# Hybrid decoder step on one core: transpose banks, the issuer of value loads, and the order of expert chunks

## Chip, core and metric

One NeuronCore of a Trainium2 chip runs the kernel. The metric is device time in microseconds (us). Engines are named as in the profile: PE (TensorE), DVE (VectorE), ACT (ScalarE), POOL (GpSimd) and SP (SyncE, which here only issues transfers). All data is 32-bit float.

## What is computed

Two decoder layers over 256 prompt tokens and a sample group of 8 sequences with 4 tokens each, 288 rows of width 1024. Cut to what matters:

```python
for layer in range(2):
    qa, ka, va, qb, kb, vb = split(x @ w_in[layer])            # 8 heads of 64 in each of the mixers a and b
    oa = dilated_mixture(qa, ka, va)      # prompt: causal; sample: window cache of 1024 keys, by stride
    ob = stick_breaking(qb, kb, vb)       # prompt: causal; sample: cache of 8 pages of 128 keys by page_table
    x  = layer_norm(ALPHA * x + concat(rms_norm(oa), rms_norm(ob)) @ w_o[layer])
    if layer == 0: f = (silu(x @ w_gate) * (x @ w_up)) @ w_down                      # 2816 columns
    else:          f = sum(gate[e] * swiglu(x, we_gate[e], we_up[e], we_down[e])     # top 2 of 8 experts,
                           for e in range(8))                                        # 3584 columns each
    x  = layer_norm(ALPHA * x + f)
# outputs: x, and the new key and value rows and shifted window buffers of both layers
```

## The kernel before

The program is written engine by engine, with semaphores between them. A layer runs: projections; attention; the merge with `w_o`; the feed-forward part (dense in layer 0, experts in layer 1).

**Attention.** Its order is written out once, in `attention_order` (line 190), and PE, ACT and DVE each walk the same list `ORDER`. There are four phases of 13 units: phases 0 and 1 take the cached keys of sequences 0 to 3 and 4 to 7, phases 2 and 3 their cached values. A unit is 1 MB in one of nine positions (`POSITIONS`) of the ring buffer. A key unit (`key_unit`, line 916) is four transpose units of four 128x128 transposes each (`transpose_unit`, line 798; its instructions appear as L803 in the profile), each copied out of its bank by ACT (`copy_unit`, line 1204, L1206), and then the scores of the key unit before it (`keys_scored`, L903). Transposes alternate between banks 0 and 1: unit u waits until unit u - 2 has been copied. A value unit (`value_unit`, L959) is four products.

The 16 heads of the prompt are strewn among these units at the places in `HEAD_PLACES`. A head has a score step (`head_scores`, L867 and L868), then a mask (`mask`, L1478), exponentials on ACT and weights on DVE (`head_weights`, L1502), and a step "probs" (`head_values`, line 871): three transposes of the weights, a wait for ACT's copy of them, three products with the values (L881 to L883), and DVE's copy of the outputs (`take`, L1522, L1523 or L1525). Where a "probs" and a "score" have the same place, "probs" comes first, and the score of the next head waits for that output copy, because scores and outputs share bank 6 (`bank6_free`, line 854). Heads 0 to 7 are of the stick-breaking kind with long weights on DVE; heads 8 to 15 are of the softmax kind. "weigh" is the work on the weights of the sample group (L1543 to L1551), "turn" transposes them, "select" sums the outputs of the sample group.

**Loads.** SP issues, in program order: the projections' weights, then the 26 key units (line 639; a "half" is four pages, each found by a page number read from on-chip memory with `page_numbers`, line 561), then both halves of `w_o`, and so on. POOL issues the 26 value units (line 767), each with four page numbers read on POOL, and in their midst 16 small stores of new window rows (L782). `position_free` (line 583) makes the issuer wait until the unit nine places earlier has been used.

**Experts.** Eight experts are taken in four pairs, a heavy one with two or three blocks of 64 tokens (the last pair: one) and a light one with one block. An expert has 7 chunks of 512 columns; `chunks_of` (line 248) groups them in stages 0-1, 2-3, 4-5 and 6, so three double chunks come first and one single chunk last, and the two experts of a pair take turns by stage. For each block and stage: gate product "G" (L1111), up product "U" (L1111), transposes "T" (L1102) and down product "D" (L1122); after the last stage a scatter (L1129) adds into the output. Each chunk is three loads of 2 MB (gate, up, down), which SP issues in the order of the stages (`expert_load`, L690) into a ring of seven slots (`NSLOT`); a load waits until the load seven places earlier has been used. The loads of the first stage of expert 0 (all loads ahead of the first one of stage step 1, line 715) go out before the routing plan is known; SP then waits for the plan (line 721).

Of the kernel before, what the change touches and what calls it, by code (L numbers as in the profile page):

```python
# [57 lines left out]
SWA_TILES = 5  # L58
# [131 lines left out]
def attention_order():  # L190

    steps = []
    for phase in range(4):
        g = phase % GROUPS
        for n in range(NU):
            if phase == 1 and n == NU - 3:
                steps += [("turn", 0, 0), ("turn", 0, 1)]
            steps.append(("key", g, n) if phase < 2 else ("value", g, n))
            for kind in ("probs", "score"):
                steps += [(kind, h) for h, at in enumerate(HEAD_PLACES[kind]) if at == (phase, n)]  # L200
            if phase in (1, 2) and n == 0:
                steps.append(("weigh", phase - 1))
# [6 lines left out]
    return steps  # L209
# [38 lines left out]
def chunks_of(p):  # L248
    return [c for c in (2 * p, 2 * p + 1) if c < MOE_CHUNKS]
# [84 lines left out]
def hybrid_decode_step(nc, ins, outs):  # L334
    y_p, y_s, sbk_p, sbv_p, sbk_s, sbv_s, swk_p, swv_p, swk_s, swv_s = outs
    ctx = ExitStack()
    with ctx:
# [147 lines left out]
        for L in range(LAYERS):  # L485
            for name, n in ((("x", 6),) if L == 0 else ()) + (("k", 6), ("att", ATT_UNITS),
                                                              ("merge", 6), ("mix", 6)) + ((("ffn", 6),) if L == 0 else ()):
                tp_at[L, name] = u
                u += n
        loads = [0] * NSLOT  # L490

# [108 lines left out]
        def _(sp):  # L600
# [31 lines left out]
            for L in range(LAYERS):  # L632
# [5 lines left out]

                for n in range(2 * NU):
# [13 lines left out]
                sp.wait_ge(d_scored, SCORES * (L + 1))  # L653
                load(names[L, "wo", 0])
# [4 lines left out]
                sp.wait_ge(d_o, OUTS * (L + 1))  # L659
                sp.wait_ge(tp_full, tp_at[L, "merge"])  # L660
# [80 lines left out]
        def _(pool):  # L741
# [13 lines left out]
            for L in range(LAYERS):  # L755
# [11 lines left out]
                for n in range(2 * NU, UNITS):  # L767
                    g, k = divmod(n - 2 * NU, NU)
                    m, c = VALUE_UNITS[k]
                    dst, loaded = att[L]["units"][n % POSITIONS], value_unit_in[n % POSITIONS]  # L770
                    numbers = page_numbers(pool, [PAGES * (GSEQ * g + s) + c for s in range(GSEQ)]) if m else []
                    position_free(pool, L, n)
                    if m:
                        load_pages(pool, L, dst, "cache_sb_v", loaded, numbers)
                    elif c < SWA_TILES - 1:
                        pool.dma_start(dst, window_rows(L, "cache_swa_v", g, "near")[:, c]).then_inc(loaded, 16)
                    else:
                        load_far(pool, L, dst, "cache_swa_v", g, loaded)
                    if n == 3 * NU:
# [1047 lines left out]
```

## Time and profile before

| | us |
|---|---|
| median of 3 runs | 2231.55 |
| lowest, highest | 2222.41, 2233.89 |
| profiled execution, its time | 2232.54 |
| profiled execution, its span | 2230.8 |
| PE busy in the span | 1960.8 (88%) |
| DVE, ACT, POOL busy | 681.1, 305.3, 135.2 |
| mean granted clock of PE | 0.921 |

The span runs from the first to the last recorded instruction. A line Lnnn is a line of the program; transposes in all stages have the line of their helper. The granted clock is given as a share of full speed. The attention of layer 0 lies between about 113 and 335 us, that of layer 1 between 763 and 985 us, the experts between about 1050 and 2205 us. An idle time in a timeline is put down to the instruction whose end released the engine.

### The profile page before, as it was taken

Reading aid. Unit: us, or ns where it says so; the run is one execution under the profiler, and the core shown is the slowest. Engines: PE = TensorE matmul, PEld = TensorE weight load, DVE = VectorE, ACT = ScalarE, POOL = GpSimd, SP = SyncE. Lnnn points to the kernel's source line nnn. Section 1 sums busy time; section 2 is a strip of 40 time slices with the busy share of each in tenths; the row PEclk is TensorE's granted clock in tenths of the full one; section 3 lists DMA queues with packets and bytes.
Section 4 is the critical chain, followed back from the end, with each engine's and each line's share of the span. In section 5 each row is a group of like instructions: output and inputs, shape, how many; then the busy total and the mean of one; then the engine's idle time right before and its main releaser. Section 6 shows DMA issues by size and latency. Waiting matters only on the chain.

```text
span 2230.8 us, 23850 instructions
## 1 busy us (share of the span) xinstructions
PE 1960.8 (88%) x9394; PEld 895.3 (40%) x9394; DVE 681.1 (31%) x1058; ACT 305.3 (14%) x661; POOL 135.2 (6%) x248
## 2 busy tenths in 40 slices
PE   8988777999989988778899999999998899979783
PEld 5555323777446454234233342233342233423231
DVE  0144533343031354424412123121223212131114
ACT  0055212000000255130000010000000000000000
POOL 0002520000000003500000000000000000000000
PEclk9999878999999999668799998999998899989997
DMA  9376967799985567855389895587495589999992
GB/s 321 109 257 216 274 195 273 294 367 383 353 312 174 202 216 235 268 189 187 114 327 346 329 393 189 193 314 290 183 377 219 218 330 386 361 336 356 395 393 79
DMA packets 227251, 610.83 MB, mean 274 GB/s; under 512 B 13506, under 2 KB 16578, under 8 KB 224066
## 3 DMA queue, kind: packets, MB, share of 16 engines
q1 hardware_dynamic: 207298, 483.17, 59.6%
q0 software_dynamic: 19840, 126.11, 16.4%
q8 instruction: 77, 1.26, 0.2%
q14 instruction: 36, 0.29, 0.0%
HBM read 603.33 MB, written 72.74 MB: 303 GB/s over the span
## 4 chain that ended last, share of the span: by engine, by line
PE 79%; DVE 8%; ACT 4%; DMA 4%; issue 3%; SPq 2%; DVEq 0%; ACTq 0%
PE psum L1111 25%; PE psum L1122 12%; PE psum L1025 8%; PE psum L803 5%; PE psum L838 5%; DMA ring<-in_we_up 4%; PE psum L1042 3%; PE psum L840 3%; PE psum L1002 3%; PE psum L1129 2%; PE psum L903 2%; SPq L690 2%; PE psum L959 2%; ACT ring L1206 2%; PE psum L1089 2%
## 5 line engine op out<-in xcount | busy, mean ns | idle before, releaser
L1111 PE MATMUL psum<-ring,kv_or_h 128*64 128x512 f32 (+1 forms) x3072 | 602.9, 552 | 24.1 <-DMA ring<-in_we_up 12.4
L1111 PEld LDWEIGHTS psum<-ring,kv_or_h 128*64 128x64 f32 x3072 | 225.2, 140 | 395.7 <-issue 367.2
L1122 PE MATMUL psum<-ring,kv_or_h 128*64 128x512 f32 x1344 | 308.9, 615 | 15.5 <-ACT kv_or_h L1369 12.1
L1730 DVE TENSOR_SCALAR q_or_o<-q_or_o 128x512 f32<-128x512 f32 (+1 forms) x48 | 18.9, 394 | 604.6 <-ACT q_or_o L1362 604.6
L1122 PEld LDWEIGHTS psum<-ring,kv_or_h 128*64 128x64 f32 x1344 | 96.9, 142 | 205.4 <-issue 183.8
L803 PE MATMUL psum<-ident,ring 128*128 128x128 f32 (+1 forms) x952 | 143.9, 292 | 35.1 <-ACT ring L1206 27.2
L1025 PE MATMUL psum<-xT,ring 128*128 128x288 f32 x704 | 173.1, 410 | 0.4 <-ACT xT L1217 0.4
L803 PEld LDWEIGHTS psum<-ident,ring 128*128 128x128 f32 (+1 forms) x952 | 106.0, 146 | 111.2 <-issue 43.1
L1025 PEld LDWEIGHTS psum<-xT,ring 128*128 128x128 f32 x704 | 135.1, 192 | 38.1 <-ACT xT L1217 0.5
L1206 ACT COPY ring<-psum 128x512 f32<-128x512 f32 (+1 forms) x240 | 127.8, 572 | 119.0 <-PE psum L803 118.2
L1731 DVE RECIPROCAL q_or_o<-q_or_o 128x512 f32<-128x512 f32 (+1 forms) x48 | 141.7, 2953 | 1.7
L838 PE MATMUL psum<-ring,xT 128*128 128x512 f32 x256 | 111.1, 593 | 0.0
L1362 ACT ACTIVATE q_or_o<-psum 128x512 f32<-128x512 f32 (+1 forms) x48 | 26.1, 545 | 453.0 <-PE psum L1111 453.0
L568 POOL DMA_DIRECT2D ring<-in_cache_sb_v x128 | 69.2, 540 | 234.0 <-PE psum L803 188.8
L1764 DVE SCALAR_TENSOR_TENSOR o_or_acc<-psum,prompt_tab,o_or_acc 128x512 f32<-128x512 f32 (+1 forms) x72 | 50.6, 742 | 95.2 <-PE psum L1129 95.2
L1042 PE MATMUL psum<-ring,kv_or_h 128*128 128x512 f32 x176 | 77.9, 597 | 0.6 <-DVE kv_or_h L1625 0.6
L1369 ACT COPY kv_or_h<-psum 128x512 f32<-128x512 f32 (+1 forms) x48 | 25.6, 533 | 379.5 <-PE psum L1102 379.5
L1755 DVE TENSOR_TENSOR xT<-xT,psum 128x512 f32<-128x512 f32 (+1 forms) x48 | 29.8, 621 | 147.2 <-PE psum L1111 147.2
L838 PEld LDWEIGHTS psum<-ring,xT 128*128 128x128 f32 x256 | 48.5, 190 | 60.5 <-issue 60.0
L840 PE MATMUL psum<-xT,ring 128*128 128x288 f32 x256 | 67.2, 426 | 1.3 <-DMA ring<-in_w_in 1.0
L1002 PE MATMUL psum<-ring,q_or_o 128*128 128x512 f32 x128 | 59.8, 631 | 1.8 <-ACT q_or_o L1220 1.8
L903 PE MATMUL psum<-ring 128*32 128x512 f32 (+1 forms) x512 | 58.5, 555 | 0.0
(223 smaller groups left out, 1349.1 us busy)
## 6 DMA issues: line engine op xcount, KB each, us to landing
ring<-in_we_gate SPq DMA_DIRECT2D x56, 2048.0 KB, 12.8
ring<-in_we_up SPq DMA_DIRECT2D x56, 2048.0 KB, 15.8
ring<-in_we_down SPq DMA_DIRECT2D x56, 2048.0 KB, 15.9
ring<-in_cache_sb_k SPq DMA_DIRECT2D x128, 256.0 KB, 3.5
ring<-in_cache_sb_v POOLq DMA_DIRECT2D x128, 256.0 KB, 3.7
out<-in_cache_swa_k POOLq DMA_DIRECT2D x16, 2040.0 KB, 11.4
out<-in_cache_swa_v POOLq DMA_DIRECT2D x16, 2040.0 KB, 11.4
ring<-in_w_in SPq DMA_DIRECT2D x12, 2048.0 KB, 20.3
```

Of the source, the lines that this page charges most:

```text
L568: eng.dma_start(dst[:, j, :], cache[bass.ds(page, 1), :, :].rearrange("o p f -> (o p) f"))\
L803: last = pe.transpose(o, src, ident[0:src.shape[0], 0:src.shape[0]])
L838: last = pe.matmul(b, xTv[:, k, n * P:n * P + P], w[:, k, :], start=k == 0, stop=k == KD - 1)
L840: last = pe.matmul(b[:, 0:TOK], w[:, k, n * P:(n + 1) * P], xTv[:, k, :], start=k == 0, stop=k == KD - 1)
L903: last = pe.matmul(out, A["qblk"][g][:, m, a, s, :], keys, start=s == 0, stop=s == GSEQ - 1)
L1002: last = pe.matmul(b, qT[:, k, t * P:t * P + P], w[:, k, :], start=k == 0, stop=k == KD - 1)
L1025: last = pe.matmul(bank(2 + 2 * (f % 2) + a)[:, 0:TOK], w[:, k, j * P:(j + 1) * P], xTv[:, k, :], start=k == 0, stop=k == KD - 1)
L1042: last = pe.matmul(bank(2 + 2 * t + h)[0:ROWS[t], :], hT[:, f, t * P:t * P + ROWS[t]], w[:, f % FPC, h * CH:(h + 1) * CH], start=f == 0, s ...
L1111: last = pe.matmul(b[BT * h:BT * h + BT, 0:width], x[:, k % FPC, k // FPC, :], moving, start=k == 0, stop=k == KD - 1)
L1122: last = pe.matmul(b[BT * h:BT * h + BT, :], hT_of[:, j, half, :], f[:, h * CH:(h + 1) * CH], start=first and half == 0 and j == 0, stop=f ...
L1206: act.copy(dst, src(bank(u % 2))).then_inc(tp_free, 1)
L1731: steps.did(v.reciprocal(r, r))
```

## The change

- **Order.** The step "probs" keeps the three transposes; the product with the values becomes a step "sum" of its own, placed right after the next key or value unit (the last one at the end of the list). DVE's output copy moves with "sum". A score waits for the output copies of the "sum" steps ahead of it.
- **Banks.** Key transposes (and the projections' key transposes, "k") rotate over banks 0, 1 and 7; all others use 0 or 1, whichever the unit before did not use. A unit waits for the last unit in the same bank.
- **Issuer.** The value units are begun by SP behind the key units. The 32 page numbers of the first four sequences are read at the start of a layer's attention and held; those of the other four are read unit by unit. The first load of `w_o` stands behind the first value unit of phase 3. SP waits for the last head product before it loads the norm's gains. POOL keeps the window stores, which now come right behind its other stores.
- **Experts.** `chunks_of` groups the chunks in stages 0, 1-2, 3-4 and 5-6.

```diff
 def attention_order():
-    steps = []
+    steps, turned = [], None
...
             steps.append(("key", g, n) if phase < 2 else ("value", g, n))
+            if turned is not None:
+                steps.append(("sum", turned))
+                turned = None
             for kind in ("probs", "score"):
-                steps += [(kind, h) for h, at in enumerate(HEAD_PLACES[kind]) if at == (phase, n)]
+                heads = [h for h, at in enumerate(HEAD_PLACES[kind]) if at == (phase, n)]
+                steps += [(kind, h) for h in heads]
+                if kind == "probs" and heads:
+                    turned = heads[0]
...
-    return steps
+    return steps + [("sum", turned)]
...
+TP_BANK = {}
+for _step in ORDER:
+    for _x in range(2 + _step[2] if _step[0] == "turn" else UNITS_OF.get(_step[0], 0)):
+        _u = UNIT_AT[_step] + _x
+        _k = sum(y[0] == "key" for y in ORDER[:ORDER.index(_step)])
+        TP_BANK[_u] = (0, 1, 7)[(4 * _k + _x) % 3] if _step[0] == "key" else None
+for _u in range(ATT_UNITS):
+    if TP_BANK[_u] is None:
+        TP_BANK[_u] = next(b for b in (0, 1) if b != TP_BANK.get(_u - 1))
...
 def chunks_of(p):
-    return [c for c in (2 * p, 2 * p + 1) if c < MOE_CHUNKS]
+    return [c for c in (2 * p - 1, 2 * p) if c >= 0]
...
+                held = page_numbers(sp, range(PAGES * GSEQ))
                 for n in range(2 * NU):
...
-                        numbers = page_numbers(sp, range(first, first + PAGES // 2))
+                        numbers = page_numbers(sp, range(first, first + PAGES // 2)) if g else held[first:first + PAGES // 2]
...
-                sp.wait_ge(d_scored, SCORES * (L + 1))
-                load(names[L, "wo", 0])
+                for n in range(2 * NU, UNITS):
+                    g, k = divmod(n - 2 * NU, NU)
+                    m, c = VALUE_UNITS[k]
+                    dst, loaded = att[L]["units"][n % POSITIONS], value_unit_in[n % POSITIONS]
+                    numbers = []
+                    if m:
+                        numbers = page_numbers(sp, [PAGES * (GSEQ + s) + c for s in range(GSEQ)]) if g else held[c::PAGES]
+                    position_free(sp, L, n)
...
+                    if n == 3 * NU:
+                        sp.wait_ge(d_scored, SCORES * (L + 1))
+                        load(names[L, "wo", 0])
...
                 sp.wait_ge(d_o, OUTS * (L + 1))
+                sp.wait_ge(pv_done, 2 * HEADS * (L + 1))
...
-                for n in range(2 * NU, UNITS):
...
             def transpose_unit(u, parts, dst):
-                if u >= 2:
-                    pe.wait_ge(tp_free, u - 1)
-                for o, src in zip(dst(bank(u % 2)), parts):
+                if tp_before[u] is not None:
+                    pe.wait_ge(tp_free, tp_before[u] + 1)
+                for o, src in zip(dst(tp(u)), parts):
...
-                    bank6_free(n, before("probs", ("score", n)))
+                    bank6_free(n, before("sum", ("score", n)))
...
+                def head_sum(n):
+                    m, h = HEAD_ORDER[n]
+                    pe.wait_ge(tp_free, units + UNIT_AT["probs", n] + 1)
+                    bank6_free(before("score", ("sum", n)), n)
                     o = bank(6)[:, 384:512]
...
-                    elif step[0] == "probs":
+                    elif step[0] == "sum":
                         take(step[1])
```

## Rows read from the trace of the kernel before

**Rows 1.** windows by stage: window, length, busy (PE, PEld, DVE, ACT, POOL), clock, DMA share, GB/s.

```profile
113.60:169.90 56.30, 49.01 (x371) 30.87 (x371) 25.87 (x65) 31.79 (x59) 1.86 (x4) 0.97 0.77 256
...
228.20:281.00 52.80, 37.27 (x230) 15.49 (x231) 33.86 (x54) 11.05 (x27) 28.36 (x52) 0.77 0.91 274
281.00:330.00 49.00, 38.82 (x207) 15.55 (x207) 15.38 (x45) 9.29 (x31) 9.49 (x16) 0.78 0.71 208
...
932.30:982.00 49.70, 41.30 (x202) 15.10 (x202) 14.91 (x43) 9.29 (x31) 9.52 (x16) 0.71 0.61 195
```

**Rows 2.** windows of the last pair of experts: its start and the rest.

```profile
1980.00:1988.00 8.00, 8.00 (x30) 2.51 (x30) 1.40 (x2) 0.00 (x0) 0.00 (x0) 0.74 0.39 144
...
2008.00:2016.00 8.00, 8.00 (x32) 2.54 (x30) 0.00 (x0) 0.00 (x0) 0.00 (x0) 0.78 0.56 222
...
2030.00:2184.00 154.00, 121.62 (x586) 47.93 (x586) 26.83 (x25) 7.05 (x13) 0.00 (x0) 0.94 1.04 392
```

**Rows 3.** PE timeline, key stage: start, us, line, operation, count [idle before <- releaser].

```profile
137.16 1.15 PE L803 MATMUL psum<-ident,ring 128*128 128x128 f32 x8 [0.29 <-ACT ring L1206]
...
145.48 1.15 PE L803 MATMUL psum<-ident,ring 128*128 128x128 f32 x8 [0.84 <-ACT ring L1206]
```

**Rows 4.** ACT timeline, key stage: copies of two transpose units.

```profile
137.85 1.08 ACT L1206 COPY ring<-psum 128x512 f32<-128x512 f32 x2 [0.26 <-PE psum L803]
```

**Rows 5.** PE waits, 113.6 to 169.9: us in total, times, longest.

```profile
PE psum L803 <- ACT ring L1206: 5.3, 11, 0.8
```

**Rows 6.** PE timeline around the score of head 6.

```profile
226.79 0.43 PE L881 MATMUL psum<-kv_or_h,ring 128*128 128x64 f32 x2 [0.62 <-ACT ring L1206]
...
228.14 0.46 PE L867 MATMUL psum<-k_or_ln,q_or_o 64*128 64x128 f32 x2 [0.47 <-DVE o_or_acc L1525]
```

**Rows 7.** PE waits, 183.9 to 228.2.

```profile
PE psum L803 <- ACT ring L1206: 3.2, 9, 0.8
```

**Rows 8.** DVE timeline, phase 2: the output copy of head 6.

```profile
251.15 0.29 DVE L1525 COPY o_or_acc<-psum 128x128 f32<-128x128 f32 x1
```

**Rows 9.** PE timeline, phase 2 to the first unit of phase 3.

```profile
260.05 0.55 PE L803 MATMUL psum<-ident,ring 128*128 128x128 f32 x3 [2.19 <-DVE ring L1513]
...
268.87 0.55 PE L803 MATMUL psum<-ident,ring 128*128 128x128 f32 x3
...
271.58 0.46 PE L867 MATMUL psum<-k_or_ln,q_or_o 64*128 64x128 f32 x2 [0.66 <-DVE o_or_acc L1523]
...
281.00 3.58 PE L959 MATMUL psum<-ring,sb_probT 128*32 128x512 f32 x16 [1.52 <-issue]
```

**Rows 10.** PE waits, 281 to 330.

```profile
PE psum L881 <- ACT ring L1206: 4.4, 7, 0.6
PE psum L867 <- DVE o_or_acc L1523: 4.0, 6, 0.7
```

**Rows 11.** issue timelines of SP (layers 0 and 1) and POOL.

```profile
46.74 0.43 SPq L650 DMA_DIRECT2D ring<-in_cache_swa_k  x1
49.83 6.27 SPq L568 DMA_DIRECT2D ring<-in_cache_sb_k  x8
95.04 0.34 SPq L650 DMA_DIRECT2D ring<-in_cache_swa_k  x1
...
685.64 6.29 SPq L568 DMA_DIRECT2D ring<-in_cache_sb_k  x8
744.49 0.34 SPq L650 DMA_DIRECT2D ring<-in_cache_swa_k  x1
...
282.91 2.30 POOL L568 DMA_DIRECT2D ring<-in_cache_sb_v  x4 [2.26 <-issue]
```

**Rows 12.** SP timeline, first expert loads behind the plan.

```profile
1067.42 34.63 SPq L690 DMA_DIRECT2D ring<-in_we_gate  x2
```

**Rows 13.** PE timeline, last expert, single chunk.

```profile
2179.76 3.67 PE L1111 MATMUL psum<-ring,kv_or_h 128*64 128x256 f32 x32 [1.69 <-DMA ring<-in_we_up]
```

**Rows 14.** PE timeline, layer 1, transposes at the lower clock.

```profile
879.52 1.97 PE L803 MATMUL psum<-ident,ring 128*128 128x128 f32 x8 [0.63 <-ACT ring L1206]
```

More of the change, by code:

```diff
@@ L489, in hybrid_decode_step, with tp @@
                 u += n
+        tp_bank = []
+        for u0, name in sorted((u0, name) for (_, name), u0 in tp_at.items()):
+            if name == "att":
+                tp_bank += [TP_BANK[x] for x in range(ATT_UNITS)]
+            else:
+                tp_bank += [(0, 1, 7)[x % 3] if name == "k" else x % 2 for x in range(6)]
+        tp_before = [next((y for y in reversed(range(x)) if tp_bank[y] == tp_bank[x]), None) for x in range(len(tp_bank))]
         loads = [0] * NSLOT
+        def tp(u):
+            return bank(tp_bank[u])
         def slot_view(s, k=KD):
@@ L652, in _ @@
                         load_pages(sp, L, dst, "cache_sb_k", loaded, numbers)
-                sp.wait_ge(d_scored, SCORES * (L + 1))
-                load(names[L, "wo", 0])
+                for n in range(2 * NU, UNITS):
[6 more added lines that the diff above has]
+                    position_free(sp, L, n)
+                    if m:
+                        load_pages(sp, L, dst, "cache_sb_v", loaded, numbers)
+                    elif c < SWA_TILES - 1:
+                        sp.dma_start(dst, window_rows(L, "cache_swa_v", g, "near")[:, c]).then_inc(loaded, 16)
+                    else:
+                        load_far(sp, L, dst, "cache_swa_v", g, loaded)
+                    if n == 3 * NU:
+                        sp.wait_ge(d_scored, SCORES * (L + 1))
+                        load(names[L, "wo", 0])
                 last = max(n for n in range(UNITS) if n % POSITIONS < 2)
@@ L766, in _ @@
                             .then_inc(stored_kv, 16)
-                for n in range(2 * NU, UNITS):
[L768 to L779, printed above, removed]
-                        for w, out in enumerate((swk_s, swv_s)):
-                            for b in range(NS):
-                                pool.dma_start(out[L, b, PAST - DEC:PAST].rearrange("t h d -> t (h d)"),
-                                               kv[DEC * b:DEC * b + DEC, 2, w, :]).then_inc(stored_win, 16)
+                for w, out in enumerate((swk_s, swv_s)):
+                    for b in range(NS):
+                        pool.dma_start(out[L, b, PAST - DEC:PAST].rearrange("t h d -> t (h d)"),
+                                       kv[DEC * b:DEC * b + DEC, 2, w, :]).then_inc(stored_win, 16)
                 if L == 0:
@@ L979, in _ @@
                         head_values(step[1])
+                    elif step[0] == "sum":
+                        head_sum(step[1])
                     elif step[0] == "key":
@@ L1205, in copy_unit @@
                 act.wait_ge(tp_full, u + 1)
-                act.copy(dst, src(bank(u % 2))).then_inc(tp_free, 1)
+                act.copy(dst, src(tp(u))).then_inc(tp_free, 1)
             def to_feature(u, dst, gains=None):
@@ L1212, in to_feature @@
                         n = u + 2 * t + g
-                        src = bank(n % 2)[:, 0:4 * r].rearrange("p (j r) -> p j r", j=4)
+                        src = tp(n)[:, 0:4 * r].rearrange("p (j r) -> p j r", j=4)
                         out = dst[:, 4 * g:4 * g + 4, t * P:t * P + r]
@@ L1300, in _ @@
                             act.wait_ge(tp_full, u + 2)
-                            b = bank((u + 1) % 2)
+                            b = tp(u + 1)
                             act.copy(weight_tiles(swa_probT, 4, 1), of_rows(b[:, 0:P]))
@@ L1575, in _ @@
                         head_weights(step[1])
-                    elif step[0] == "probs":
+                    elif step[0] == "sum":
                         take(step[1])
```

3 lines of the change are left out of this document (removed).

## Prediction

> **What bounds the kernel now.** The profiled execution took 2232.54 us (span 2230.8), 1 us over the median of the three runs shown, so I make the sum against it and change nothing for the difference. I read three views: the windows by stage, to see where TensorE (PE) stands idle; PE's waits and its timeline in those stages, to see what ends each stall; and the SP and POOL issue rows with the expert-stage windows, to see whether loads can follow. PE is the bound nearly everywhere. The stages where it is not are the two attention stages: the first half of phase 0 has PE busy 49.01 of 56.30 us, and the two value phases 37.27 of 52.80 and 38.82 of 49.00 us, at a granted clock of 0.77 and 0.78 against 0.97 in the key stage [rows 1]. Layer 1's last stage looks the same (41.30 of 49.70 at 0.71 [rows 1]), so I work out layer 0 and double it. The last pair of experts is bound by loads: DMA share 1.04 at 392 GB/s [rows 2].
>
> **Key transposes over three banks.** Of the four units of a key unit the third waits for the first unit's copy: 0.29 us, and 0.84 us where a head's exponential stands ahead of the copies on ACT [rows 3]. A copy takes half of 1.08 us, 0.54 [rows 4], as long as a unit of transposes (half of 1.15 [rows 3]). With a third bank the third unit starts at once and the fourth finds the first copy done, so 0.29 goes to 0 and 0.84 to about 0.30. ACT is next: four copies are 2.2 us of a key unit of about 3.4, so it does not become the bound. Until score 4, 5.3 us of such waits stand in the list [rows 5]; four of them keep 0.3 and about 0.2 remains after each of three probability units, which leaves 3.5 us of gain.
>
> **Head sums one step later.** Today PE waits 0.62 us for ACT's copy between a head's transposes and its product [rows 6]; three heads in that stretch give 1.8 us. Until score 4 the gain is 3.5 + 1.8 = 5.3 us. From score 4 to the second key unit of phase 1, DVE's weights and ACT's exponentials set the pace, so I count nothing there, and -0.3 us for the sum that moves behind the key unit. From there to score 6: 3.2 us of copy waits [rows 7] less 0.3, one head 0.4, and score 6 itself: it starts at 228.14; the product ahead of it starts at 226.79 after 0.62 us of waiting, so the transposes had ended at 226.17 [rows 6], and with no product and no output copy between them score 6 starts 2.0 us sooner. Together 5.3 us.
>
> From score 6 to score 7 the path is DVE alone, up to the output copy at 251.15 for which score 7 waits [rows 8]. DVE takes its steps in order, and output copy 5 (0.29 us, as that row) now stands behind the weights of head 6: -0.3 us. From head 7's transposes at 260.05 to head 8's at 268.87 [rows 9] the two waits around the product go, 0.62 and 0.47 as in [rows 6]: 1.1 us. Score 9 now follows head 8's transposes after 0.55 us where it took 2.71 (268.87 to 271.58 [rows 9]): 2.2 us, and the turn behind it and the first value unit at 281.00 move with it. Phase 2 gives 3.0 us.
>
> **Phase 3** is the largest term and the least certain. Waits for copies are 4.4 us (7) and for output copies 4.0 us (6) [rows 10]; both go, 8.4 us, less 0.8 for the sum of head 8 that moves in: 7.6 us if the clock stays as it is. If it stays high, the busy 38.82 us at 0.78 shrink to some 30 us (38.82 x 0.78), to which come about 0.5 us in each of six sums (a sum waits until the next head's scores are masked) and 3 us for the last selection: 36 us, a gain of 13 less 0.8, so 12. The key stage keeps 0.97 while PE idles 7.3 of 56.3 us, 13% [rows 1]; phase 3 would idle 6 of 36, near that row. I take 11 and keep 7.6 and 14 as ends. At its end the last sum stands behind the selection, but the squares on ACT were held by that selection's adds on DVE anyway; I take 0, with -2 as the bad end.
>
> The layer's sum is 5.3 - 0.3 + 5.3 + 3.0 + 11 = 24.3 us. Two layers give 48.6; layer 1's windows are slightly longer, so I take 50, with 38 and 66 as ends.
>
> **Value units begun by SP.** POOL spends 2.26 us on four page numbers and 2.30 us on four issues for each unit [rows 11]. SP's four number reads take 2.7 us (from the end of the issue at 46.74 to 49.83) and eight issues with four reads between them 6.27 us, so a unit with its reads costs SP 4.4 us and one with held numbers 1.8 [rows 11]. The 32 numbers read ahead cost SP about 21 us in each layer, before the first key load. What hides them: SP has issued its last early half at 56.1 and waits for projections until 95.04; in layer 1 from 691.9 to 744.49 [rows 11]. Without that cover it would be 21 us a layer. Queued behind each wait for a position are now the value units behind the keys, one wo load, and whatever follows on SP; the positions come free in that very order, and the scores that the wo load waits for are done by then. For phase 3 the eight units with reads need 8 x 4.4 = 35 us after about 9 us of phase 2; the last is then issued 44 us after phase 2 began, and PE wants it near 54. So 0, with 10 us to spare. POOL's window stores go out before the value phase; they are 16 small transfers and nobody waits for them before the dense stage.
>
> On this the Trainium skill (Perfetto Trace Analysis, DMA Optimizations) says to spread DMAs over several issuing engines where descriptor generation is the bound. By that, moving them all to SP would be the wrong way; the trace has SP free for tens of us, so here it is no term of the sum.
>
> **Single chunk first.** The matmuls are the same. Before the plan is known only three loads are now in flight, not six: the rest leave SP at 1067.42 [rows 12]. A 2 MB load takes 5.35 us at 392 GB/s [rows 2], so the next step's three land by about 1085, when PE is still busy with the first expert's two blocks. Cost between 0 and 16 us (three loads); I take 1. In the last pair, the loads idle while the full ring waits for PE to free slots: share 0.39 and 0.56 in two stretches of 8 us [rows 2], against 1.04, some 9 us lost. With single steps first, slots come back after 3.7 us in place of 7 (a 256-column product is 3.67 us [rows 13]), but one at a time: I get about the same loss, -2 to +3. At the end, after the last up-projection load, two down loads follow in place of one, so the last up product starts 5.35 us earlier against the end of the loads, is 3.5 us longer, and the down product is 4 us longer: +2. In all I take +2, between -3 and +24 (16 at the start and 8 at the end, nothing hidden).
>
> Forecast: 2232.5 - 50 + 2 = 2184 us, from 2164 (-66 - 3) to 2204 (-38 + 10).
>
> **Rivals.**
> SP becomes the issuer that everybody waits for: phase 3 then follows SP, about 8 x 4.4 = 35 us plus landing, and gives back its 11 us a layer: 2206, worse if issues are slow. For it: all issues stand in one row. Against: the slack of 10 us.
> ACT, not the banks, holds the transposes (copies 0.54 us against units of 0.57): then the 3.5 and 2.9 us a layer stay, 2197.
> The expert order costs its full bound, +24 instead of +2: 2206.
> Slower: the clock. If cycling over three banks makes PE drop to the low of its two levels (1.2 GHz) in the key units, eight transposes take 1.97 us as at 879.52 [rows 14] and not 1.15; two such groups cost 1.64 us a key unit, 85 us for 52 units: 2269. It decides from 36 of the 52 units on (50 - 2 gained plus 11, by 1.64). Against: the key stage holds 0.97 today while it has more pauses than it will have. The Trainium skill (TensorE: Matmul & The Clock Gate, A second HAM failure mode: psum-queue depth-cycling) tells of a kernel whose clock swung because PE paused between groups as it cycled banks; by that rule this rival comes true. The trace so far disagrees: two banks cycle here at 0.97.
> That the change does not do what it says I see no room for, beyond ACT's case: banks, order and issuer are fixed in the program.
>
> **How the numbers follow.** Forecast's case 0.68 (2164 to 2204), SP late 0.11 (2200 to 2225), ACT 0.06 (2197), expert order 0.09 (2200 to 2225), clock 0.06 (over 2240). The range 2160 to 2208 holds the first, the third and about half of the second and fourth, so over 8 in 10. About 0.5% (11 us) is what a measurement of this kernel can tell from no change. Faster: 0.68 + 0.08 + 0.06 + 0.04 = 0.86. Same: the rest of SP late and expert order, 0.08. Slower: 0.06.
>
> **What would show it.** The waits of PE's transposes for ACT's ring copies fall from 8.5 us in the two stretches of [rows 5, 7] to about 2; the waits of the head product for its copy and of scores for output copies vanish; phase 3 lasts 36 to 41 us in place of 49, with a granted clock over 0.85 if I am right on it. POOL issues no cache_sb_v. PE waits for no value load. The stretch from score 6 to the output copy that frees score 7 stays 23 us. From the first expert product to the last the time stays within 10 us. I am wrong if phase 3 shows waits for DMA, if the key stage's clock falls under 0.9, or if PE waits for expert loads before the last pair.

## The result and the profile after

The changed kernel took 2160.35 us (median of four runs, 2150.92 to 2165.20) beside 2228.81 us for the kernel before in the same comparison: ratio 0.969, interval 0.964 to 0.973. The forecast was 2184 us with a range from 2160 to 2208. The direction was right, and the gain was 68.5 us where 48.5 was forecast. The median stands at the low end of the range, and the profiled execution is past it: that one took 2157.28 us with a span of 2155.5, against 2232.54 and 2230.8 before, so the two profiles differ by 75.3 us.

This table divides the two spans by the starts of the same instructions in PE's timeline (first key transposes, score 6, first product with wo, first router product, first gate product of the experts, end of the last down product). "Again" is a second profile of the changed kernel, taken with the experiments. All figures in us.

| stage | before | after | again | gain (before to after) | forecast |
|---|---|---|---|---|---|
| key stages, layers 0 and 1, first key transposes to score 6 | 228.2 | 196.1 | 198.6 | 32.1 | 20.6 |
| value stages, layers 0 and 1, score 6 to wo | 240.1 | 211.6 | 203.0 | 28.5 | 28.0 |
| experts, first gate product to last down product | 1129.0 | 1116.3 | 1116.5 | 12.7 | -2 |
| everything else | 633.5 | 631.5 | 629.1 | 2.0 | 0 |

The forecast column is the sum of the prediction's own terms: twice 5.3 - 0.3 + 5.3, and twice 3.0 + 11. Three views show where the attention's gain sits. First the windows by stage of the kernel after, with the columns of [rows 1]: until score 4, to score 6, to phase 3's first value unit, phase 3, and phase 3 of layer 1.

```profile
113.30:161.10 47.80, 45.01 (x371) 29.83 (x371) 26.64 (x68) 30.32 (x59) 10.45 (x21) 1.00 0.96 296
161.10:211.70 50.60, 44.39 (x377) 29.35 (x373) 26.89 (x38) 30.97 (x62) 0.00 (x0) 0.97 0.77 251
211.70:264.20 52.50, 40.58 (x235) 16.22 (x236) 33.62 (x53) 11.43 (x28) 0.00 (x0) 0.71 0.93 301
264.20:301.00 36.80, 35.13 (x205) 14.94 (x206) 14.41 (x43) 8.79 (x30) 0.00 (x0) 0.81 0.71 233
886.40:920.00 33.60, 31.48 (x204) 13.47 (x205) 14.29 (x43) 8.79 (x30) 0.00 (x0) 0.91 0.77 245
```

The first stretch fell from 56.30 to 47.80 us [rows 1]. Look at its first busy figure too: PE is busy 45.01 us where it was busy 49.01, for the same 371 matmuls. The granted clock, 0.97 then and 1.00 now, is a part of that, but not only idle time went; the first experiment separates the two. Phase 3 of layer 0, from its first value unit to the last head's transposes, takes 36.8 us where it took 46.2, at a granted clock of 0.81, and in layer 1 33.6 us where it took 48.0, at 0.91. The second profile of the same kernel has 31.3 and 31.5 us, both at 1.00:

```profile
261.10:292.40 31.30, 28.71 (x204) 12.49 (x205) 14.29 (x43) 8.80 (x30) 0.00 (x0) 1.00 0.97 271
878.60:910.10 31.50, 28.75 (x205) 12.49 (x206) 14.30 (x43) 8.79 (x30) 0.00 (x0) 1.00 0.97 260
```

Next PE's waits in the two stretches of [rows 5, 7] (who waits for whom: us, times, longest), first until score 4, then from the second key unit of phase 1 to score 6.

```profile
PE psum L834 <- ACT ring L1241: 1.9, 6, 0.4
```

```profile
PE psum L834 <- ACT ring L1241: 0.6, 2, 0.4
```

They were 5.3 and 3.2 us; 2.5 us are left of 8.5. In phase 3 the two rows of [rows 10], 4.4 us for ACT's copies and 4.0 us for output copies, are gone, and nothing there waits for a load (in the second profile PE waits 1.1 us for value loads in all):

```profile
PE psum L914 <- issue: 1.7, 4, 0.4
PE psum L992 <- issue: 1.5, 1, 1.5
```

Last, PE's timeline from head 7's transposes to phase 3, which answers [rows 9].

```profile
243.89 0.68 PE L834 MATMUL psum<-ident,ring 128*128 128x128 f32 x3 [2.29 <-DVE ring L1548]
...
253.15 0.90 PE L834 MATMUL psum<-ident,ring 128*128 128x128 f32 x3
253.98 0.79 PE L898 MATMUL psum<-k_or_ln,q_or_o 64*128 64x128 f32 x2
...
264.16 1.94 PE L992 MATMUL psum<-ring,sb_probT 128*32 128x512 f32 x8 [1.52 <-issue]
```

Score 9 follows head 8's transposes after 0.83 us where it took 2.71. But head 8's transposes themselves come 9.26 us after head 7's, where they came 8.82 us after, though the two waits between them are gone: three transposes take 0.90 us here and 0.55 before. PE runs at its lower clock.

### The profile page after: what moved, and what is told of

It reads as the page before. It is cut to its first block, busy times and chain, and to the rows that moved or that the text cites. A ratio compares the mean times of both kernels' runs of the same rounds, so it can differ in the third digit from the quotient of the medians.

```text
span 2155.5 us, 23565 instructions
## 1 busy us (share of the span) xinstructions
PE 1929.1 (89%) x9394; PEld 892.7 (41%) x9394; DVE 680.8 (32%) x1058; ACT 299.5 (14%) x661; POOL 45.0 (2%) x88
## 4 chain that ended last, share of the span: by engine, by line
PE 81%; DVE 8%; DMA 4%; issue 3%; ACT 3%; SPq 1%; DVEq 0%; ACTq 0%
PE psum L1146 26%; PE psum L1157 13%; PE psum L1060 8%; PE psum L869 5%; PE psum L834 5%; DMA ring<-in_we_up 4%; PE psum L1077 4%; PE psum L871 3%; PE psum L1037 3%; PE psum L1164 2%; PE psum L936 2%; PE psum L992 2%; PE psum L1124 2%; PE psum L1137 1%; DVE o_or_acc L1799 1%
## 5 line engine op out<-in xcount | busy, mean ns | idle before, releaser
L834 PE MATMUL psum<-ident,ring 128*128 128x128 f32 (+1 forms) x952 | 132.3, 285 | 22.9 <-ACT ring L1241 15.8
L1060 PEld LDWEIGHTS psum<-xT,ring 128*128 128x128 f32 x704 | 135.0, 192 | 38.1 <-ACT xT L1252 0.5
L1241 ACT COPY ring<-psum 128x512 f32<-128x512 f32 (+1 forms) x240 | 122.4, 580 | 106.2 <-PE psum L834 105.9
L869 PEld LDWEIGHTS psum<-ring,xT 128*128 128x128 f32 x256 | 48.5, 190 | 60.5 <-issue 60.0
L871 PEld LDWEIGHTS psum<-xT,ring 128*128 128x128 f32 x256 | 51.5, 202 | 17.0 <-ACT xT L1252 1.4
## 6 DMA issues: line engine op xcount, KB each, us to landing
out<-in_cache_swa_v POOLq DMA_DIRECT2D x16, 2040.0 KB, 11.7
```

Source lines behind the costliest of these rows:

```text
L834: last = pe.transpose(o, src, ident[0:src.shape[0], 0:src.shape[0]])
L869: last = pe.matmul(b, xTv[:, k, n * P:n * P + P], w[:, k, :], start=k == 0, stop=k == KD - 1)
L871: last = pe.matmul(b[:, 0:TOK], w[:, k, n * P:(n + 1) * P], xTv[:, k, :], start=k == 0, stop=k == KD - 1)
L1060: last = pe.matmul(bank(2 + 2 * (f % 2) + a)[:, 0:TOK], w[:, k, j * P:(j + 1) * P], xTv[:, k, :], start=k == 0, stop=k == KD - 1)
L1241: act.copy(dst, src(tp(u))).then_inc(tp_free, 1)
```

## The experiments

Each kernel was timed in five rounds beside the kernel before; medians and ratios are of those runs. Stage times are worked out as in the table above.

**Two banks in the changed kernel.**

```diff
-        TP_BANK[_u] = (0, 1, 7)[(4 * _k + _x) % 3] if _step[0] == "key" else None
+        TP_BANK[_u] = (0, 1)[_u % 2] if _step[0] == "key" else None
-                tp_bank += [(0, 1, 7)[x % 3] if name == "k" else x % 2 for x in range(6)]
+                tp_bank += [x % 2 for x in range(6)]
```

> The kernel after, with key transposes on two banks in turn again; head sums, SP's value units and the expert order stay as in after. Forecast's theory: a third bank removes only the waits that the list shows, 0.29 us in a key unit without head work, some 6 us a layer, so about 12 us over after: 2172 us. Rival (drain): each pause also empties PE's pipeline, so that a key unit costs 3.43 us and not 2.95; 0.48 us in each of 52 units is 25 us: 2185 us, and key units without head work take about 3.4 us again in the trace. The waits of the transposes for the copies come back in both.

Measured: 2186.4 us, ratio 0.983 (0.981 to 0.986). The key stages take 221.3 us where after takes 196.1, so the third bank is worth 25.2 us (22.7 against the second profile of after, 198.6): the drain theory, not the forecast. (The expert stage, which has no edit here, was another 11.7 us longer, 1128.0 us; more on that below.) PE's timeline of one key unit without head work, with two banks and behind it the same unit of the kernel after:

```profile
129.91 3.10 PE L834 MATMUL psum<-ident,ring 128*128 128x128 f32 x19
...
134.66 1.04 PE L834 MATMUL psum<-ident,ring 128*128 128x128 f32 x8
136.00 1.15 PE L834 MATMUL psum<-ident,ring 128*128 128x128 f32 x8 [0.29 <-ACT ring L1241]
137.07 1.07 PE L936 MATMUL psum<-ring 128*32 128x512 f32 x8
```

```profile
130.62 2.65 PE L834 MATMUL psum<-ident,ring 128*128 128x128 f32 x19
...
134.91 2.00 PE L834 MATMUL psum<-ident,ring 128*128 128x128 f32 x16
136.84 1.07 PE L936 MATMUL psum<-ring 128*32 128x512 f32 x8
```

From the first transpose to the product: 137.07 - 134.66 = 2.41 us with the pause, 136.84 - 134.91 = 1.93 without it. The pause costs 0.48 us and its row says 0.29. The other 0.19 us are in the busy columns, 1.04 + 1.15 against 2.00. The row ahead of them is worse: 19 transposes take 3.10 or 2.65 us, and the 0.45 us between them stand in no wait at all: the longest idle time inside that row is 0.13 us, and the view prints none so short. The window until score 4 says the same as a whole:

```profile
110.70:164.20 53.50, 47.40 (x371) 29.51 (x371) 26.06 (x64) 31.82 (x59) 9.69 (x20) 1.00 0.84 263
```

53.5 us against 47.8: of the 5.7 us, 2.4 are busy time (47.40 against 45.01), at a clock of 1.00 in both. And 52 key units by 0.48 are about 25 us, what the two layers gained.

**Three banks alone, on the kernel before.** The kernel before with the bank table and the helper `tp` of the change and nothing else.

> The kernel before with three banks for the key transposes alone. If a pause costs the drain too, as the kernel with two banks indicates (its key stages are 25.2 us longer than after's in the two layers), the key stages shrink here by 25 us as well: 2229 - 25 = 2204, ratio 0.989. If a part of these 25 us is only there together with the moved head sums (ACT's copies then come at other times), it is 13 to 20 us, ratio 0.991 to 0.994. The value phases stay as in before, 237 to 240 us from score 6 to the first output product in the two layers together.

Measured: 2206.1 us, ratio 0.988 (0.985 to 0.991). Key stages 203.4 us against 228.2: 24.8 us, so the bank term stands by itself and does not need the moved sums. The value stages, 244.2 us, gained nothing.

**Head sums directly behind their transposes, in the changed kernel.**

```diff
-            if turned is not None:
-                steps.append(("sum", turned))
-                turned = None
...
-                steps += [(kind, h) for h in heads]
-                if kind == "probs" and heads:
-                    turned = heads[0]
+                for h in heads:
+                    steps += [(kind, h)] + ([("sum", h)] if kind == "probs" else [])
```

> The kernel after, with each head's sum directly behind its transposes, as in before; three banks, SP's value units and the expert order stay. Forecast's theory: the split alone is 18.2 us a layer (1.8 + 2.4 - 0.6 + 3.0 + 11, and small terms), so 36 us over after: 2197 us; of it 20 us or more in the two value phases 3. Rival 1 (drain and banks): what the attention gained beyond the forecast belongs to the banks, the split then about 38: 2198. Rival 2: SP as issuer of the value units, not the split, sped up the value phases; then only some 15 to 20 us come back (2178) and phase 3 stays under 40 us.

Measured: 2192.9 us, ratio 0.988 (0.985 to 0.991), 32 us over after. The value stages are back at 235.3 us (after 211.6 and 203.0), the key stages give back 4.0 us (1.6 against the second profile). PE's waits in phase 3 of layer 0 are those of [rows 10] to the tenth:

```profile
PE psum L910 <- ACT ring L1237: 4.4, 7, 0.6
...
PE psum L894 <- DVE o_or_acc L1554: 4.0, 6, 0.7
```

So the value stages' gain needs the split, as forecast; SP as issuer does not bring it by itself.

**Head sums one step later alone, on the kernel before.** Two banks, POOL's value units, the old expert order, and the "sum" step of the change.

> The kernel before with each head's sum one step later, alone; two banks, POOL's value units, the old expert order. Theory: the key stages gain 4 to 8 us, the value phases 20 to 22 of the 28 to 34 us that they gain in after, since POOL's 4.6 us a unit leaves PE waiting for value loads a few us a layer: 2200 to 2206, ratio 0.987 to 0.990. Rival: issuer and split are independent, the value phases gain their 30 us here too: 2192, ratio 0.983.

Measured: 2204.3 us, ratio 0.988 (0.985 to 0.991). Key stages 221.1 us, a gain of 7.1 (forecast 7.8 for this part); value stages 226.2, a gain of 13.9 us, where they gain 28.5 and 37.1 in the two profiles of after. PE's waits in the value phases of layer 0 show what holds the rest:

```profile
PE psum L989 <- DMA ring<-in_cache_swa_v: 5.3, 2, 4.3
```

In layer 1 it is 5.6 us for the same loads and 2.2 us for cache_sb_v. Split and issuer are not independent.

**Value units by POOL, in the changed kernel.** SP's loop over value units goes and POOL's loop of the kernel before stands again, with the 16 window stores behind the first unit of phase 3.

> The kernel after, with the value units begun by POOL as in before; banks, head sums and expert order stay. Forecast's theory: who begins the value units changes nothing for PE, 2160 us as after, within 3 us. Rival: POOL at 4.6 us a unit (2.26 for the numbers, 2.30 for the issues) becomes what the shorter phase 3 waits for: it needs some 41 us from the first positions of phase 2 freed on for nine units with reads; phase 3 then shows PE or its chain waiting for value loads and the time grows by 5 to 20 us, 2165 to 2180.

Measured: 2174.2 us (2164.31 to 2177.24), ratio 0.977 (0.975 to 0.980), where after has 0.969 and, in its second comparison, 0.967: some 14 to 20 us slower by the medians. The profile is of the fastest of its runs; its value stages take 217.5 us, 6 and 14 us more than in the two profiles of after. POOL's timeline and PE's row in phase 3 of layer 1, and behind them SP's timeline of the kernel after for the same units:

```profile
853.29 2.36 POOL L595 DMA_DIRECT2D ring<-in_cache_sb_v  x4 [2.17 <-issue]
855.64 7.94 POOL L811 DMA_DIRECT2D out<-kv_or_h  x16
865.34 2.35 POOL L595 DMA_DIRECT2D ring<-in_cache_sb_v  x4 [1.76 <-issue]
869.97 2.32 POOL L595 DMA_DIRECT2D ring<-in_cache_sb_v  x4 [2.28 <-issue]
...
893.24 2.32 POOL L595 DMA_DIRECT2D ring<-in_cache_sb_v  x4 [2.27 <-issue]
...
898.54 2.21 POOL L608 DMA_DIRECT2D ring<-in_cache_swa_v  x4
```

```profile
920.90 1.93 PE L990 MATMUL psum<-ring,swa_probT 128*32 128x512 f32 x8 [3.27 <-DMA ring<-in_cache_swa_v]
```

```profile
851.14 1.98 SPq L595 DMA_DIRECT2D ring<-in_cache_sb_v  x4
...
856.40 30.12 SPq L595 DMA_DIRECT2D ring<-in_cache_sb_v  x28
...
896.81 1.76 SPq L608 DMA_DIRECT2D ring<-in_cache_swa_v  x4
```

A unit costs POOL 4.6 us, as read in [rows 11], and phase 3 at full clock uses two units in 4.6 us. SP is no faster at a unit with reads: from the end of its first unit to the end of the next seven it takes 886.52 - 853.12 = 33.40 us, 4.8 each where the prediction has 4.4. What sets the two apart is the place of the window stores. They hold POOL for 7.94 us between its first unit and its second, so its last unit with page numbers is out at 895.56, 9.0 us after SP's. The four loads of the phase's last unit begin less than 2 us later than SP's, but take 16.9 us (median) from issue to landing, where SP's take 8.4:

```profile
DMA to landing us min/median/max: 14.9/16.9/20.7
```

```profile
DMA to landing us min/median/max: 7.2/8.4/10.1
```

PE waits 3.27 us for them and comes out of the wait at the lower clock (8 products in 1.93 us; the unit ahead of the wait took 1.06). So this kernel prices the issuer edit as a whole, the moved stores included; POOL as issuer with the stores out of the way was not run. The Trainium skill (Perfetto Trace Analysis, DMA Optimizations) says that balancing DMAs over several engines may help where descriptor generation is the bottleneck. No run here divides the value units between two issuers.

**SP as issuer alone, on the kernel before.** Two banks, sums behind their transposes, the old expert order.

> The kernel before with SP beginning the value units (and reading 32 page numbers ahead), alone. Forecast's theory: 0, ratio 0.998 to 1.002, since PE's value phase is slower than POOL's 4.6 us a unit as long as PE waits for the head copies. Rival: the 14 us that POOL costs in the kernel after (2174 against 2155 to 2160) are gained here too, ratio 0.994.

Measured: 2224.9 us, ratio 0.9985 (0.996 to 1.001): nothing, as forecast. While PE waits for its head copies, POOL keeps up.

**The old expert order, in the changed kernel.**

```diff
-    return [c for c in (2 * p - 1, 2 * p) if c >= 0]
+    return [c for c in (2 * p, 2 * p + 1) if c < MOE_CHUNKS]
```

> The kernel after, with the old expert order (double, double, double, single); the attention stays as in after. Forecast's theory: the new order costs 2 us, so without it 2158 us (2155 to 2163). Rival 1: the new order itself saves the 11 us that the expert stage is shorter (from its first gate product to the last product 1125.1 us where it was 1136.3): 2171 us, with the first half-width step of expert 0 and the last pairs as places. Rival 2: the 6 us at the start come from the granted clock, which happened to be back at 2.4 GHz before the first product because of what runs ahead of it, and only some 4 us belong to the order: 2164 us.

Measured: 2158.7 us, ratio 0.970 (0.968 to 0.973), against 0.969 (0.964 to 0.973) and 0.967 (0.965 to 0.969) for after. By the medians that is between 2 us less than after and 7 us more, and the intervals overlap. Here are the windows of the four pairs, of this kernel and then of after (columns as in [rows 1]):

```profile
995.80:1278.90 283.10, 263.44 (x1284) 94.08 (x1284) 69.86 (x91) 23.77 (x45) 0.00 (x0) 0.97 0.85 319
1278.90:1626.00 347.10, 331.01 (x1623) 117.74 (x1621) 87.79 (x91) 24.02 (x45) 0.00 (x0) 0.97 0.68 255
1626.00:1903.60 277.60, 256.66 (x1234) 90.54 (x1232) 73.07 (x78) 17.70 (x33) 0.00 (x0) 0.95 0.84 314
1903.60:2121.50 217.90, 175.34 (x790) 63.86 (x788) 46.52 (x46) 9.19 (x17) 0.00 (x0) 0.91 0.91 343
```

```profile
1004.80:1285.70 280.90, 263.71 (x1286) 95.36 (x1286) 69.93 (x91) 23.80 (x45) 0.00 (x0) 0.97 0.90 336
1285.70:1630.40 344.70, 329.10 (x1624) 118.08 (x1623) 87.80 (x91) 24.14 (x45) 0.00 (x0) 0.98 0.69 256
1630.40:1905.80 275.40, 254.91 (x1235) 90.80 (x1233) 73.10 (x78) 17.72 (x33) 0.00 (x0) 0.96 0.86 321
1905.80:2121.10 215.30, 176.15 (x790) 64.52 (x788) 46.54 (x46) 9.20 (x17) 0.00 (x0) 0.91 0.93 351
```

Each pair is 2.2 to 2.6 us shorter with the new order, 9.4 in all. The first of the four, with the start of the stage, is no exception, so three loads in flight in place of six cost nothing that shows. Three other kernels with the new order have longer pairs; they come at the end of the next part.

**The new expert order alone, on the kernel before.** The same edit the other way round.

> The kernel before with the new expert order alone. Forecast's theory: 2 us slower than before, 2226 to 2233 us, ratio 1.001. Rival (low clock on narrow products): around the scatters and gathers between two pairs the granted clock falls to 1.2 GHz, and a 256-column product loses less there than a 512-column one; in after the four pairs take 280.9, 344.7, 275.4 and 215.3 us from first gate product to first gate product, in the kernel with the old order 283.1, 347.1, 277.6 and 217.9; so each pair is 2.2 to 2.6 us shorter, 9 us in all, ratio 0.996, and pairs 1 and 2 of this run take about 345 and 275 us.

Measured in eleven runs: 2227.7 us, ratio 0.9987 (0.9973 to 1.0001), so between 6 us faster and no change. Its profile, of the fastest of the eleven (2216.83 us), has the expert stage at 1119.2 us, with 344.7 and 275.4 us for the second and third pair and 217.9 for the last, no less than with the old order. The profiles promise more than the timed runs show; the kernels below have this stage at one of two lengths.

**The changed kernel again.**

> The kernel after, unchanged, as the mark for the three runs beside it: 2160 us, between 2150 and 2166 as in its four runs.

Measured: 2154.4 us (2149.01 to 2163.97), ratio 0.967 (0.965 to 0.969). The spread within one kernel is 15 us. Between its two profiles the value stages differ by 8.6 us, 211.6 and 203.0, and nothing else by more than 4.

**PE kept busy in phase 2.** A helper that transposes the identity into a bank that nothing reads at the time; the added results are not used.

```diff
+                    if step == ("score", 7):
+                        pe.wait_ge(sb_exped, 2 * GROUPS * L + 3)
+                        fill(28, 2)
+                    elif step == ("probs", 7):
+                        fill(20, 3)
+                    elif step == ("turn", 1, 0):
+                        fill(8, 2)
```

> The kernel after with transposes of the identity into a free bank in PE's idle times of phase 2: 28 ahead of score 7, 20 ahead of head 7's transposes, 8 ahead of the turns; their results are not used. Theory (the forecast's 3 us of phase 2 were earned and lost again to the clock): in after PE sits idle 4.6 us ahead of score 7, and the granted clock is 0.56 over the next 28.8 us in both layers, in which PE is busy 23.5 us; with PE busy the clock stays at 2.4 GHz, the stretch from score 7 to the first value unit of phase 3 takes some 20 us in place of 28.8, phase 3's first pairs 4.6 us in place of 7.6; 10 to 18 us a layer, 2125 to 2140 us. Rival (DVE sets the pace of phase 2, whatever the clock): the stretch keeps 27 to 29 us and the fillers only delay PE, 2160 to 2168 us.

Measured: 2154.4 us, ratio 0.966 (0.964 to 0.967), the same as after within the measurement, so the 10 to 18 us a layer did not come. PE's timeline at the ends of two parts of phase 2 (from score 7 to head 7's transposes, from there to phase 3) and the windows of the two parts:

```profile
233.49 0.46 PE L903 MATMUL psum<-k_or_ln,q_or_o 64*128 64x128 f32 x2 [1.36 <-DVE o_or_acc L1572]
...
241.22 0.55 PE L834 MATMUL psum<-ident,ring 128*128 128x128 f32 x3 [1.80 <-DVE ring L1560]
...
260.50 1.07 PE L997 MATMUL psum<-ring,sb_probT 128*32 128x512 f32 x8 [1.52 <-issue]
```

```profile
233.50:241.20 7.70, 5.93 (x48) 3.32 (x48) 6.39 (x13) 0.61 (x1) 0.00 (x0) 1.00 1.05 357
241.20:260.50 19.30, 16.87 (x71) 8.47 (x72) 6.03 (x14) 5.04 (x16) 0.00 (x0) 0.65 0.89 309
```

From score 7 to phase 3 it takes 260.50 - 233.49 = 27.0 us in place of 28.7 (after) and 28.0 (after again). In the first part DVE sets the pace, as the rival had it: PE waits for it at a clock of 1.00. In the second the clock falls to 0.65 (0.51 in after), and there the rival is wrong. A row of DVE in that part, and the window of the same steps in layer 1 of the kernel with the sums one step later alone, show it:

```profile
252.88 0.56 DVE L1525 SCALAR_TENSOR_TENSOR ring<-psum,ring 128x384 f32<-128x384 f32 x1 [5.32 <-PE psum L904]
```

```profile
895.00:909.10 14.10, 9.69 (x63) 4.57 (x64) 5.92 (x14) 4.92 (x16) 6.76 (x13) 1.00 0.90 258
```

DVE waits 5.32 us for PE here, and at a clock of 1.00 the steps that take 19.3 us with fillers (8 of them here) and 20.3 in after are done in 14.1. So a high clock would shorten phase 2, as the theory had it, but these fillers did not bring one. They were transposes alone; no run filled with products. Phase 3 ran at 0.95 and 1.00 in this profile, but that is not shown to be the fillers' doing either, since the second profile of after has 1.00 without them. The value stages take 199.0 us against 211.6 and 203.0, and the expert stage of this profile, 1128.0 us against 1116.3, took most of that or more back.

**Fillers in the merge and mix stages too.** The same, with `fill(24, 7)` ahead of the merge transposes and `fill(40, 7)` ahead of the second tile of the mix transposes.

> As the kernel with fillers in phase 2, and 24 more transposes of the identity ahead of the merge transposes and 40 between the first and second token tile of the mix transposes, in both layers, where PE idles 5.7 and 6.0 us in after. Theory: merge and router stages (granted clock 0.53 to 0.69 and 0.56 in after, with PE busy 9.6 and 18.2 us) gain 3 to 8 us a layer over the kernel with fillers in phase 2 alone. Rival: DVE and ACT set the pace there, so that nothing is gained, or the fillers delay PE by up to 2 us at each place.

Measured: 2154.3 us (2143.83 to 2162.30), ratio 0.967 (0.965 to 0.969): no difference in time. Its profiled run, with a span of 2142.0 us the shortest profile of all, has the value stages at 198.5, layer 0's wo to layer 1's keys at 413.8 against 416.6, router to first gate product at 22.0 against 23.8 and the experts at 1119.3. About 5 us in the stages named, and as much spread in the runs.

**The sum of head 3 alone put back.**

```diff
-                if kind == "probs" and heads:
+                if kind == "probs" and heads == [3]:
+                    steps.append(("sum", 3))
+                elif kind == "probs" and heads:
                     turned = heads[0]
```

> The kernel after with the sum of head 3 alone (phase 1, unit 0) directly behind its transposes again. Theory: in after PE gets to the second key unit of phase 1 earlier, waits 3.93 us there for ACT and comes out of it at 1.2 GHz (32 score products in 1.94 us, 1.08 us where the sums are not moved); with the sum ahead of the wait the stretch from score 4 to score 5 takes 35.3 to 36 us in place of 36.7 to 38.2, 1 to 2 us a layer, ratio 0.001 better than after. Rival: that low clock is a matter of chance and stays; no difference in the stretch.

Measured: 2160.0 us, ratio 0.969 (0.966 to 0.972), the same as after. PE's timeline in the second key unit of phase 1, here and then in after:

```profile
170.34 1.10 PE L836 MATMUL psum<-ident,ring 128*128 128x128 f32 x4 [2.83 <-ACT ring L1243]
171.37 1.93 PE L938 MATMUL psum<-ring 128*32 128x128 f32 x32
```

```profile
172.13 0.82 PE L834 MATMUL psum<-ident,ring 128*128 128x128 f32 x4 [3.93 <-ACT ring L1241]
172.88 1.94 PE L936 MATMUL psum<-ring 128*32 128x128 f32 x32
```

The wait is 1.1 us shorter, yet 32 products take 1.93 us as in after, and as in the kernel before, where the sums are not moved. The stretch from score 4 to score 5 is 0.7 us shorter in each layer than in the first profile of after, 1.6 and 2.2 us shorter than in the second. The lower clock there is no consequence of that sum's place alone.

## Why the prediction was wrong in size

**Key transposes over three banks: right mechanism, half its size.** The step that failed is the sentence that prices a pause by the wait row: "0.29 goes to 0", 3.5 and 2.9 us a layer, 12.8 us in all. Measured are 25.2 us (two banks put back; 22.7 by the second profile of after) and 24.8 (three banks alone). A pause costs 0.48 us: the row's 0.29 and 0.19 of time that the trace books as busy, because transposes on either side of it no longer overlap; some pauses are in no row. The Trainium skill (TensorE: Matmul & The Clock Gate, Step-by-step: what each phase is for) says that in a stream the end of one product overlaps the start of the next and that an isolated one can't hide it; the trace agrees, with 1.04 + 1.15 us for sixteen transposes with a pause and 2.00 without. These are 12 of the 20 us by which the gain exceeds the forecast, and the one error that kernels with a single edit show. What else the gain has beyond the forecast lies in the clock of the value stages and in the expert stage, where two profiles of one program, or two kernels with the same stage, differ by 9 to 12 us.

**Score 4 to the second key unit, "-0.3".** It was -0.9 in layer 0: PE reaches the wait for ACT earlier and waits longer (3.93 us), as the run with head 3's sum shows. **Score 6, "2.0 us sooner"** and the heads of phases 0 and 1: the split's share of the key stages is 7.1 us alone and 4.0 in the changed kernel, forecast 7.8. From score 4 to score 5 the changed kernel takes 35.2 us in both layers without the split and 37.0 and 36.7 with it, which is most of what is missing.

**Score 6 to phase 3.** The path from score 6 to score 7 is DVE's alone, as said: 23.45 us before, 23.74 after, the forecast +0.3. Behind it, "phase 2 gives 3.0 us" came out as 0.7 in layer 0 and 2.3 in layer 1 of after, 1.4 and 3.4 in the second profile. The two waits went, and score 9 came 1.9 us sooner after head 8's transposes (2.2 forecast), but PE ran the stretch at a granted clock of 0.56, which the sum left out. With fillers (0.75 and 0.74) it gained 2.4 and 4.9, and in layer 1 of the kernel with the split alone, at 0.91, it took 22.5 us, a gain of 8.7.

**Phase 3.** Forecast 11, between 7.6 and 14. To the last head's transposes the gain is 9.4 and 14.4 us in the first profile of after, and 14.9 and 16.5 in the second. The waits vanished, as said; what the clock adds differs between the profiles of the same program (0.81 and 0.91 in the first, 1.00 twice in the second). Together the value stages gained 28.5 us by one profile of after and 37.1 by the other, 28 forecast. So the mechanism was right, and that the first profile meets the forecast this closely is luck.

**Value units by SP: 0 alone, and a condition of the rest.** Nothing alone (0.9985), as costed, and SP's slack held, though a unit with reads costs 4.8 us and not 4.4. But the term was costed against a slow phase 3. In the fast one POOL's loop, with the stores in its midst, makes PE wait for loads: 14 to 20 us by the medians, 6 and 14 us in the value stages of the profiles. The sum had no error from this, since it let phase 3 run free; the price of the edit was only misnamed. By ratios the four parts alone gain 1.2, 1.2, 0.15 and 0.13%, 2.7% in all, and together 3.1 to 3.3%; the difference, 10 to 14 us, would fit that loss, but it is no larger than the intervals of these ratios together.

**Single chunk first: not +2, and the rest unsettled.** +2 was forecast, between -3 and +24. Alone it measures 0 to -6 us; with the new attention the medians lie between +2 and -7, and the intervals overlap. The start is not longer, so the 1 us for fewer loads in flight was not there. Where +2 was put, the last pair is 2.6 us shorter in after but 3.4 us longer in the three kernels with the long expert stage. What I call the stage's 12.7 us in the table is not all the order's: 3.3 of it are at the start, ahead of the second step, where the kernel before runs longer at the lower clock than the changed kernel with the old order does (12 gather products take 5.58 us there and 4.37 here).

**The rivals.** SP late: PE waits for no value load in the first profile of after, and 1.1 us in the second. ACT holding the transposes: sixteen transposes run in 2.00 us without a wait, so no. The clock over three banks: the key stage was granted 1.00 and 0.97. The Trainium skill's case of a clock that swings as PE cycles through banks (TensorE: Matmul & The Clock Gate, A second HAM failure mode: psum-queue depth-cycling) did not come true here.

**What stays open.** Which of the two lengths the expert stage takes, 1116 to 1119 us or 1128, with the same instructions and no edit in it. With the new order six profiles show the first and three the second (two banks, fillers, head 3's sum); with the old one all five lie between 1125.7 and 1129.0. The last two pairs make most of the difference: 278.7 and 221.3 us in the three longer ones, 275.4 and 215.3 in after, 277.6 and 217.9 with the old order. In the longer ones the granted clock is lower, 0.89 and not 0.91 in the last pair of the kernel with fillers. So the 9.4 us between the two orders in two profiles may be the order's own or this choice. Open too is what decides the clock in phases 2 and 3, and how much of the issuer edit is the stores' place.

## What to carry to other kernels

Price a wait of TensorE not by its row but by the whole unit: start to start with the pause and without it. Here the row showed 0.29 of 0.48 us, and a busy figure that falls with the same instruction count is the sign. And cost an edit that does nothing alone against the schedule that the other edits leave: the issuer edit was worth nothing before, and 6 us or more after.

## What was not expected of the hardware

The granted clock was 0.65 over 19.30 us in which PE was busy 16.87 us, right behind 20 filler transposes, and 1.00 over 14.10 us of the same steps in which it was busy 9.69; busy rows do not by themselves tell that the clock is high. One program ran phase 3 of layer 0 at 0.81 in one profile and at 1.00 in the next, 36.8 and 31.3 us. The same expert instructions took 1116 or 1128 us in different kernels.
